# Convolution stage: modulation shift moved into projection biases, first weights requested in another order

### What does this kernel compute?

```python
m = jax.nn.silu(cvec) @ w + b                    # 6 vectors of 1024: shift, scale, gate, ...
h = _rmsnorm(x, norm_pre) * (1.0 + scale) + shift
u = h @ w_in                                     # 1024 -> 3*512 + 2*512
gate_b = u[..., :512]
gate_c = u[..., 512:1024]
xa = u[..., 1024:1536]
ub = u[..., 1536:] + cf_b_in
ya = gate_b * _depthwise_conv(gate_c * xa, sc_w)               # width 3
z = ub[..., :512] * jax.nn.sigmoid(ub[..., 512:])
z = _depthwise_conv(z, cf_dw_w) + cf_dw_b                      # width 31
z = jax.nn.silu(_layernorm(z, cf_ln_g, cf_ln_b))
out = jnp.concatenate([ya, z], axis=-1) @ w_out + b_out
```

### Which lines change?

The shift is no longer added to the normalised block of layer 0's input: `pre` writes the scaled chunks straight to `HB`. The shift vector is copied to a bf16 tile `shc` instead; TensorE multiplies it, as two columns (latent, context), with each slice of `cw1` and `cw2`, and VectorE writes the products, with `cf_b_in` where it belongs, to `bcv`. From there they enter as per-partition biases: in the sigmoid and product of the first projection, and in the copy and the products of the second. In step 0 TensorE makes the four scale groups first, then the sums of block 0 and the banks of `ci` 0 and 1, then the four shift groups, and the sums of block 1 stand behind `ci` 3. GpSimd requests `cw1[0]` and `cw1[1]` between the scale and the shift groups. SyncE's program is unchanged.

```diff
 PAIRS_DONE = {0: (0,), 1: (1, 2), 2: (3,), 3: (4, 5), 4: (6,), 5: (7,)}
-ADA_FIRST = (4, 5, 6, 7, 0, 1, 2, 3)
+ADA_SCALE = (4, 5, 6, 7)
+ADA_FIRST = ADA_SCALE + (0, 1, 2, 3)
 ADA_SLOTS = {0: (8, 9), 1: (10, 11), 2: (12,), 7: (13, 14), 8: (15, 16), 9: (17,), 10: (18,), 11: (19, 20), 12: (21, 22), 13: (23,)}
 TAP_SLOTS = {0: (4, 5), 1: (6, 7), 2: (8, 9), 3: (10, 11)}
...
@@ -583,6 +588,10 @@
             return awbz[(ng - 13) % 5], awz_ld[(ng - 13) % 5]
         return awbl, awl_ld
 
+    def unshifted(no):
+
+        return jobs[no][2] in ((0, 0),)
+
     def h_out(no, c):
 
...
@@ -639,7 +646,7 @@
 
     def ada_ring(l, ng):
 
-        return (ba if ng < ADA_EARLY else bp) if l else b4 if ng < 8 else bd
+        return (ba if ng < ADA_EARLY else bp) if l else ba if ng < 4 else b4 if ng < 8 else bd
 
     def ada1_slot(ng):
 
...
@@ -806,18 +813,42 @@
 
         pe.wait_ge(*cs_ok.at("ctx"))
         pe.wait_ge(*const_ok.at("all"))
-        for i_, ng in enumerate(ADA_FIRST):
+        for ng in ADA_SCALE:
             for _ in ada(0, ng):
                 pass
-            if i_ == 5:
-                for c in range(0, 8, 2):
-                    sums(0, 1, c)
+        for c in range(0, 8, 2):
+            sums(0, 1, c)
+
+        def glu_bias(ci):
+
+            b = ba.take(("cb", ci), cbv, ci)
+            for u in ba.free:
+                pe.wait_ge(*u[0].at(u[1]))
+            pe.wait_ge(*shc_ok.at(0))
+            for half in range(2):
+                for kc in range(8):
+                    i = pe.matmul(ps[b][:, 2 * half:2 * half + 2], cw1[ci][:, kc, half * 128:(half + 1) * 128], shc[:, kc, :],
+                                  start=(kc == 0), stop=(kc == 7))
+            i.then_inc(*cbm.inc(ci))
+
+        def conv3_bias(ci):
+
+            b = b4.take(("cb3", ci), cbv, ("3", ci))
+            for u in b4.free:
+                pe.wait_ge(*u[0].at(u[1]))
+            for j3 in range(3):
+                for kc in range(8):
+                    i = pe.matmul(ps[b][:, 2 * j3:2 * j3 + 2], cw2[ci][:, kc, j3 * 128:(j3 + 1) * 128], shc[:, kc, :],
+                                  start=(kc == 0), stop=(kc == 7))
+            i.then_inc(*cbm.inc(("3", ci)))
 
         for k in range(CONV_STEPS):
             key = jobs[k][0]
             for ci in range(4):
                 if k == 0:
                     pe.wait_ge(*cw1_ld[ci].at(0))
+                    if ci >= 2:
+                        glu_bias(ci)
                 for half, who in ((0, "a"), (1, "s")):
                     b = bz.take((who, ci, k), zg, (ci, k))
                     for u in bz.free:
@@ -825,12 +856,18 @@
                     for q, (gt, grp, lt, n, v) in enumerate(conv_h(k)):
                         for kc in range(8):
                             if ci == 0 and half == 0 and q == 0:
-                                pe.wait_ge(*(nhd if kc % 2 else nh).at((key, kc)))
+                                pe.wait_ge(*nt.at((key, kc)))
                             i = pe.matmul(ps[b][:, 256 * q:256 * q + n], cw1[ci][:, kc, half * 128:(half + 1) * 128],
                                           HB[grp][:, kc, lt:lt + n], start=(kc == 0), stop=(kc == 7))
                     i.then_inc(*cin.inc((who, ci, k)))
-                    if k + 1 < CONV_STEPS and (ci, half) in ((0, 1), (1, 0)):
-                        for c in (4, 6) if ci else (0, 2):
+                    if (k, ci, half) == (0, 1, 1):
+                        for ng in ADA_FIRST[4:]:
+                            for _ in ada(0, ng):
+                                pass
+                        glu_bias(0)
+                        glu_bias(1)
+                    if k + 1 < CONV_STEPS and (ci, half) in (((0, 1), (1, 0)) if k else ((3, 0), (3, 1))):
+                        for c in (4, 6) if (half == 0) == (k > 0) else (0, 2):
                             sums(k + 1, 1, c)
 
         def conv3_in(ci, k):
...
             if n_ < 20:
                 if k == 0:
                     pe.wait_ge(*cw2_ld[ci].at(0))
+                    conv3_bias(ci)
                 conv3_in(ci, k)
             for y in Y_STEPS[k]:
...
@@ -1202,7 +1240,7 @@
                 squares(no, 1, 2 * i, xblk[no % 2][:, 2 * i:2 * i + 2, :n])
             yield from k.till("r1")
             rstd(no, 1)
-            for c in range(8):
+            for c in range(0 if unshifted(no) else 8):
                 yield from k.till("mod", c)
                 modulate(no, c)
 
...
@@ -1269,26 +1307,29 @@
 
             if k:
                 act.wait_ge(*zg.at((ci, k - 1)))
+            act.wait_ge(*cbv.at(ci))
             act.wait_ge(*cin.at(("s", ci, k)))
-            act.activation(tmpf[ci][:], ps[bz.of[("s", ci, k)]], AF.Sigmoid, bias=cv("cfbin", 4 + ci), scale=1.0
+            act.activation(tmpf[ci][:], ps[bz.of[("s", ci, k)]], AF.Sigmoid, bias=bcv[:, 4 + ci, k // 4:k // 4 + 1], scale=1.0
                            ).then_inc(*cact.inc(("s", ci, k)))
 
         squares_in(0)
         rstd(0, 1)
-        for c in range(0, 8, 2):
-            modulate(0, c)
         for k in range(CONV_STEPS):
             more = k + 1 < CONV_STEPS
+            if k == 0:
+                for ci in range(4):
+                    gate(ci, 0)
+                    if ci == 1:
+                        squares_in(1)
+                rstd(1, 1)
+                continue
             if more:
                 squares_in(k + 1)
             gate(0, k)
             if more:
                 rstd(k + 1, 1)
-                modulate(k + 1, 0)
             gate(1, k)
             gate(2, k)
-            for c in (2, 4, 6) if more else ():
-                modulate(k + 1, c)
             gate(3, k)
 
         def evacuate31(g):
...
+                act.wait_ge(*cbv.at(("3", ci)))
+                act.activation(tmpf[n_ % 2][:], ps[b4.of[("gc", ci, k)]], AF.Identity, bias=bcv[:, 9 + 3 * ci, k // 4:k // 4 + 1], scale=1.0).then_inc(*cact.inc(("gc", ci, k)))
             for y in Y_STEPS[k]:
                 if n_ >= 3:
                     cy = ci - 1 if k == 0 else ci
                     if len(y_hist) >= 2:
                         act.wait_ge(*yaw.at(y_hist[-2]))
                     act.wait_ge(*cin.at(("gb", cy, y)))
-                    act.activation(tmpf[2 + len(y_hist) % 2][:], ps[b4.of[("gb", cy, y)]], AF.Copy).then_inc(*cact.inc(("gb", cy, y)))
+                    act.activation(tmpf[2 + len(y_hist) % 2][:], ps[b4.of[("gb", cy, y)]], AF.Identity, bias=bcv[:, 8 + 3 * cy, y // 4:y // 4 + 1], scale=1.0).then_inc(*cact.inc(("gb", cy, y)))
                     y_hist.append((cy, y))
             for g in (DW_SLOTS[n_] if n_ < 6 else ()):
                 evacuate31(g)
...
@@ -1520,16 +1562,17 @@
             if c == 0:
                 dve.wait_ge(*nrs.at((key, 1, "exp")))
                 dve.wait_ge(*mod_ok.at((l, "A", s, 1)))
+            if unshifted(no):
+                x, r = xblk[no % 2][:, c, :n], nrs_of(no, 1)[:, :n]
+                if sub_layer is None and v:
+                    x, r = (t.rearrange("p (q n) -> p q n", q=2) for t in (x, r))
+                dve.scalar_tensor_tensor(h_out(no, c), x, A_(l, s, c, v), r, ALU.mult, ALU.mult).then_inc(*nt.inc((key, c)))
+                return
             if len(pre_hist) >= 4:
-                dve.wait_ge(*pre_hist[-4][0].at(pre_hist[-4][1]))
-            by_dve = sub_layer is None and c % 2
-            pre_hist.append((nhd if by_dve else nh, (key, c)))
+                dve.wait_ge(*nh.at(pre_hist[-4]))
+            pre_hist.append((key, c))
             dve.scalar_tensor_tensor(ntmp[c % 4][:, :n], xblk[no % 2][:, c, :n], A_(l, s, c, v), nrs_of(no, 1)[:, :n],
                                      ALU.mult, ALU.mult).then_inc(*nt.inc((key, c)))
-            if by_dve:
-                dve.wait_ge(*nt.at((key, c)))
-                dve.tensor_scalar(h_out(no, c), h_in(no, c), B_(l, s, c, v), None, ALU.add
-                                  ).then_inc(*nhd.inc((key, c)))
 
         def norm(no, plan):
             k = Clock(plan)
...
@@ -1644,16 +1687,37 @@
         for g in range(4):
             taps(g)
         dve.wait_ge(*c_ld.at("all"))
-        for ng in ADA_FIRST:
+        for ng in ADA_SCALE:
             for _ in ada(0, ng):
                 pass
         for c in range(8):
             pre(0, c)
+        for ng in ADA_FIRST[4:]:
+            for _ in ada(0, ng):
+                pass
+        dve.wait_ge(*mod_ok.at((0, 3, 1)))
+        dve.tensor_copy(shc[:], mod[:, 0, 0:8, :]).then_inc(*shc_ok.inc(0))
+
+        def glu_bias(ci):
+
+            dve.wait_ge(*cbm.at(ci))
+            for half in range(2):
+                dve.tensor_scalar(bcv[:, 4 * half + ci, :], ps[ba.of[("cb", ci)]][:, 2 * half:2 * half + 2], cv("cfbin", 4 * half + ci), None, ALU.add
+                                  ).then_inc(*cbv.inc(ci))
+
+        def conv3_bias(ci):
+
+            dve.wait_ge(*cbm.at(("3", ci)))
```

(48 more changed lines are left out.)

### What does the profiler show before the change?

How to read it: one execution, slowest core, us unless ns; L and a number is a source line. 1 busy time by engine, 2 the same in 40 slices (tenths; PEclk the granted TensorE clock), 3 DMA queues, 4 the chain that set the end, 5 groups by cost and what they waited for, 6 DMA issues and landing times.

```text
span 2567.3 us, 38740 instructions; the slowest of 8 cores (2551.9 to 2567.3 us)
## 1 busy us (share of the span) xinstructions
PE 2355.7 (92%) x12912; PEld 1181.2 (46%) x13144; DVE 1125.8 (44%) x1664; ACT 1322.7 (52%) x1820; POOL 180.9 (7%) x258
## 2 busy tenths in 40 slices
PE   2889997899999999888799999999898999999997
PEld 1355543455555554544333333333344455555544
DVE  3623645732005412667255676666555621034213
ACT  2633446531125524557699999999755511133122
POOL 1000000000000000234200000000000000000000
PEclk8999999999999999999899999999999999999999
DMA  9372453774236751731321000001225733436522
GB/s 201 97 133 45 113 115 107 181 158 79 43 60 129 162 108 53 172 76 44 68 50 34 1 1 1 1 1 34 54 94 157 185 62 59 80 85 165 118 46 99
DMA packets 105356, 222.83 MB, mean 87 GB/s; under 512 B 15824, under 2 KB 38704, under 8 KB 104784
## 3 DMA queue, kind: packets, MB, share of 16 engines
q0 software_dynamic: 28640, 109.77, 24.8%
q1 hardware_dynamic: 76528, 110.58, 13.3%
HBM read 278.07 MB, written 43.06 MB: 125 GB/s over the span
## 4 chain that ended last, share of the span: by engine, by line
PE 79%; ACT 6%; DVE 6%; issue 5%; DMA 3%; SPq 0%; POOL 0%; ACTq 0%; DVEq 0%; POOLq 0%
PE psum L776 28%; PE psum L1091 10%; PE psum L1109 9%; PE psum L797 7%; PE psum L748 7%; PE psum L730 4%; PE psum L689 3%; PE psum L843 2%; PE psum L1033 1%; DVE ntmp L1911 1%; PE psum L854 1%; PE psum L885 1%; DMA xblk<-x 1%; DMA awb<-ada_w 1%; ACT nsqA L1156 1%
## 5 line engine op out<-in xcount | busy, mean ns | idle before, releaser
L776 PE MATMUL psum<-HB,wgu 128*128 128x512 bf16 (+1 forms) x4144 | 769.8, 344 | 4.4 <-issue 0.2
L1483 ACT ACTIVATE pT<-psum 128x1024 bf16<-128x1024 f32 (+1 forms) x608 | 561.8, 999 | 47.8 <-PE psum L1091 42.6
L776 PEld LDWEIGHTS psum<-HB,wgu 128*128 128x128 bf16 x4224 | 413.5, 98 | 349.1 <-issue 6.0
L1597 DVE TENSOR_TENSOR actb<-psum,tmpf 128x512 bf16<-128x512 f32 (+1 forms) x264 | 159.0, 602 | 676.7 <-PE psum L776 598.7
L1247 ACT ACTIVATE tmpf<-psum 128x512 f32<-128x512 f32 (+1 forms) x264 | 137.0, 522 | 410.6 <-PE psum L776 410.3
L1911 DVE RECIPROCAL ntmp<-psum 64x512 f32<-64x512 f32 x80 | 268.4, 3355 | 153.0 <-PE psum L1109 138.4
L748 PE MATMUL psum<-actb,wdb 128*128 128x512 bf16 (+1 forms) x1041 | 194.3, 343 | 0.8
L797 PE MATMUL psum<-actb,wdb 128*128 128x512 bf16 (+1 forms) x1040 | 189.9, 343 | 1.5 <-DVE actb L1597 0.7
L1109 PE MATMUL psum<-pT,VG 128*128 128x512 bf16 (+1 forms) x601 | 177.6, 376 | 4.8 <-DVE QG L1922 4.3
L1091 PE MATMUL psum<-HB,KM 96*128 96x512 bf16 (+1 forms) x608 | 176.9, 372 | 3.9 <-issue 1.7
L1091 PE MATMUL psum<-QG,KG 128*128 128x512 bf16 (+1 forms) x588 | 174.7, 376 | 5.9 <-ACT pT L1483 2.6
(11 more groups left out here) (244 smaller groups left out, 2259.5 us busy)
## 6 DMA issues: line engine op xcount, KB each, us to landing
wgu<-wgu POOLq DMA_DIRECT2D x88, 512.0 KB, 6.3
x_scr<-xblk SPq DMA_DIRECT2D x12, 2048.0 KB, 8.0
xblk<-x_scr SPq DMA_DIRECT2D x12, 2048.0 KB, 11.9
wdb<-wdn POOLq DMA_DIRECT2D x32, 704.0 KB, 8.8
xblk<-x SPq DMA_DIRECT2D x9, 2048.0 KB, 13.4
awby<-ada_w POOLq DMA_DIRECT2D x16, 512.0 KB, 5.1
y<-xblk SPq DMA_DIRECT2D x4, 2048.0 KB, 9.2
awb<-ada_w POOLq DMA_DIRECT2D x13, 512.0 KB, 22.6
```

Source lines behind the costliest of these rows:

```text
L776: i = pe.matmul(ps[b][:, :n], wgu[s][:, kc, half * 128:(half + 1) * 128], HB[gi][:, kc, lt:lt + n], start=(kc == 0), stop=(kc == 7))
L1483: act.activation(pT[u % 4][:, :, :n], psum[:, b:b + 2, :n], AF.Exp, scale=0.125 if HEADS[j][0] == "g" else 96.0 ** -0.5).then_inc(*pe_x.in ...
L1597: dve.tensor_tensor(actb[:, hc, lt:lt + n], ps[ffn_bank(l, gi).of[("u", l, hc, gt)]][:, :n], tmpf[t_i % 4][:, :n], ALU.mult).then_inc(*hid ...
```

### What were the times without the change?

| what | us |
|---|---|
| median of 3 runs (2570.1 to 2576.29) | 2571.72 |
| profiled execution, its own time | 2568.98 |
| its span, slowest core (2) | 2567.3 |
| TensorE busy in the span | 2355.7 (92%) |
| VectorE, ScalarE busy | 1125.8, 1322.7 |
| L829, first projection, TensorE: 379 matmuls, busy | 82.5 |
| the same, idle just before them | 19.1 |
| chain that ended last: TensorE share | 79% |

### Faster or slower?

The kernel needs nearly the same time, 0.38% less.

The changed kernel takes 2564.09 us (median of 6 runs), the kernel before 2573.46 us beside it. The ratio is 0.9962 with a 95% interval of 0.9947 to 0.9976, so about 9.8 us are gained, where 13.7 us had been forecast. Some executions of either kernel are slowed by a lower clock on four or all eight cores; the ratios leave them out, which the medians do not, so gains are taken from ratios.

A forecast was written before the change was run, and what follows sets the result against it. Where the change acts, transfers bound the start, then TensorE waits for normalised input. Steps (12 us) and start (about 8) less exchange (2), bias matmuls (3.3) and waits (about 1): net 13 to 14 us, 2558 us, range 2549 to 2568.

The forecast's parts named there:

- shorter steps of the first projection: Projection steps: removing four VectorE shifts, a ScalarE shift and the last lag saves roughly 3.7 us a step, 12 us in all.
- The start: Step 0 not waiting for shift weights, second block again at about 57 us: step 1's first banks come about 8 us earlier.
- The exchange: Before the third stage: bulk weight loads hold the exchange back, taking perhaps 2 us off its some 18 us earlier start.
- The bias work of the third stage: 24 small matmuls for each of four slices give back 3.3 us, plus about 1 us of waits for the written bias.
- The strongest way to the other side: Late issue puts the second block at 74 us, step 1 begins some 8 us later, total about 2573 us; slower: 0.05.

### Why the direction was right and the sum too large

**The main cause of the gain: shorter steps of the first projection.** The prediction said that taking the shift off the block removes four VectorE additions of 0.49 us, a 0.72 us ScalarE shift ahead of the gate and a last ScalarE lag from the path from the row sums to the next step, 3.7 us a step and 12 us in all. The mechanism was right and its sum incomplete. The period fell from 20.55 to 16.05 us on the mean of the cores, and the stretch from the sums in step 1 to the end of the first stage from 74.7 to 59.6 us, a gain of 15.1 us. With the bias in place and the order of the start as before, the kernel took 2560.55 us, ratio 0.9943: the bias half makes the whole gain. Of the 4.5 us a step only 2.9 are waits that TensorE no longer has (3.2 us a step before, 0.29 after): with the chain shortened, TensorE itself sets the period, so not all of the 3.7 us could be had. The other 1.6 us, and 6.2 of the 15.1 in all, are the same matmuls at a higher granted clock (0.88 to 1.00 before, 0.99 to 1.00 after), a term that the prediction put at nothing. The waits and the clock go together in most traces: four variants of the changed kernel worked these steps, from 85 us on, at 1.00 on all their cores, and the kernel before with its later weight loads held back at 0.85 to 1.00. But that the waits bring the lower clock is not shown, since in the changed kernel with those loads held back two cores worked the steps at 0.90 to 0.92 with waits under 1 us in all.

**The start gained nothing; this step of the prediction failed.** It held that step 0 would no longer wait for the shift weights, that the second input block would land at about 57 us although issued later, and that step 1 would then begin about 8 us earlier. Measured, the sums in step 1 came at 80.8 us instead of 81.0. Step 0 did begin earlier, at 38.0 us instead of 44.4 on the mean of the cores, but nothing of it was left by step 1. The block's issue hangs on the fifth modulation group, which TensorE reached at 52.5 us on the core read, not 46, as the 32 matmuls ahead of it took 12.48 us; the block was seen at 61.0 us instead of 57.7. The reciprocal root and the eight scalings (5.39 us) now stand behind step 0 instead of under it, and TensorE waited 3.9 us for the first scaling (0.3 us with the start put back). And TensorE was slow in this part: on the same core the granted clock was 0.62 in those 32 matmuls, 0.74 between 51 and 64 us and 0.52 between 75 and 84 us, where 1.00 is 2.4 GHz and 0.50 the lower level of 1.2 GHz; ahead of the first stretch it had waited 3.87 us, ahead of the last 3.91 us. Issuing the block one group earlier gave back 1.2 us, putting the whole start back 2.3 us. So the order of the start, the second half of the change, brought no gain.

**The exchange took more than the 2 us allowed.** The 2 us were an allowance, taken from no row. Of 15.4 us gained by the end of the first stage 9.5 were left at the start of the third. TensorE waited 9 to 11 us for the last latent exchange on all eight cores (mean 9.9); in the kernel before one core had waited 11.4 us for it, five 3.0 to 3.7 and two not at all. The exchange shares its bandwidth with weight loads: 200 GB/s moved in that stretch with the DMA engines full. With the last 1.5 MB of projection weights and the 2 MB of output weights held until both exchanges had landed, the wait was 1.5 us on the mean of the cores, at most 3, and the changed kernel took 2557.76 us (ratio 0.9927, about 9 us more gained than by the change alone); the same hold brought the kernel before 5.7 us (ratio 0.9978). Without that contention the change is worth about 13 us, so by the ratios about 3 us of its worth went there, a difference that their intervals do not secure; at the end of the third stage it is 4.8 us (10.4 gained with the hold in both kernels, 5.6 without). That SyncE's and GpSimd's transfers meet is also what the Trainium skill states ("DMA: Bandwidth & Descriptors", section "Issuing engines are not separate DMA queues": transfers started by different engines "interleave" on the same 16); the trace agrees, since holding GpSimd's loads cut the wait for SyncE's exchange from 9.9 to 1.5 us. With the hold placed at the latent exchange alone the loads met the context exchange, which cost 7.4 us on the core read, and nothing was gained.

**The bias work of the third stage was costed about right, but not by the right parts.** I had put 3.3 us for 96 small matmuls and 1 us for waits; the stage grew by 3.9 us (168.7 to 172.6). Each group of 24 small matmuls delays what follows by 0.60 us (from 141.58 to 142.18 us in the kernel with the loads held), so the four cost 2.4 us, where 3.3 had been put. ScalarE's evacuations with a bias operand went from 584 to 676 ns, and TensorE's waits for them from 3.7 to 4.5 us, which is 0.9 us before rounding. The slower beginning behind the longer exchange wait is about 0.5 us: with the loads held in both kernels the stage grows by 3.4 us (167.7 to 171.1) instead of 3.9. Leaving the matmuls out shortened the stage by 1.0 us only: on one core 1.8 us had been saved after three of their four groups (133.28 to 131.51 us from the stage's start), and then the same 2 us wait on ScalarE was followed by 32 matmuls in 5.17 us instead of 3.65; so it went on five of the eight cores, against one in the changed kernel. The Trainium skill ("ScalarE: Activation LUTs", section "What ACT_TABLE_LOAD costs") gives about 93 ns for each per-partition operand; the trace agrees, with 92 ns, though the function changed with it, from `Copy` to `Identity`.

**The strongest way to the other side did not come.** It had the second block land at 74 us because it was issued late. It was seen at 61, as the weights had mostly been loaded by then and the block had the engines to itself: on the core read, issued at 53.10 us, it reached ScalarE 11.2 us later and not 27.5, and the 2.05 MB that moved from 53 to 63 us all belonged to SyncE's queue.

**The sum, term by term.** The steps gave 15.1 us where 12 had been put, the start 0.2 where 8, the exchange took 5.9 where 2, the bias work 3.9 where about 4.3. That is 5.6 us at the third stage's end in the profiled pair against the 13.7 of the forecast; that the timed gain, 9.8 us, came as near to it as it did is in part luck, since the missing start was made up in part by the clock in the steps, which had not been counted on.

**What stays open.** The profiled pair shows 5.6 us at the third stage's end and 4.3 us in the total, the timed runs 9.8 us. The profiled execution of before was 4.0 us quicker than the mean of the timed ones beside the change, that of after 1.5 us slower, which makes up the difference in the total; in which stage the others differ was not seen, since only one execution of each kernel was traced. What brings the granted clock down in the steps is open as well. And of the small matmuls' 2.4 us only 1.0 came back when they were left out: 0.8 us went, on the mean of the cores, into the 32 slower matmuls behind the 2 us wait, the remaining 0.6 us are not explained.

### What carries over to other kernels?

An additive term that a linear layer follows can leave the elementwise chain and come back as a bias of the layer's outputs; it pays where that chain, and not TensorE, sets the period of a step, and the gain is read from all waits of the step and from the clock its matmuls run at, not from the removed instructions alone (here 2.9 us a step in waits and 1.6 us in faster matmuls). Before moving work of an engine ahead of other work, look for waits in other programs that hang on its order: here a 2 MB load was tied to the fifth small group and slipped by 20 us on the mean of the cores (30.4 to 50.4 us), and the work that makes its block ready moved out from under the matmuls that had covered it. When a stage gets shorter, look at the transfers at its end: bulk loads that nobody needs soon should wait for all the small exchanges that the next stage waits for, or the wait only changes its place.

### What did the runs show of the hardware that I had not expected?

- The same wait does not always cost the same. Behind a wait of 2.1 us 32 matmuls of 256 columns took 3.65 us on seven cores and 5.32 us on one; in a kernel whose TensorE instructions up to there differ only by 72 small matmuls they took 3.65 us on three cores and 5.2 to 5.3 us on five. An edit that saves 2 us of TensorE's work can lose much of it in the clock.
- A wait of 9.71 us before a stage is followed by sixteen matmuls in 6.30 us against 3.61 without the wait, so another 2.7 us come with it; over the ten us from the end of the wait the granted clock was 0.69, against 1.00 without the wait.
- Short waits go with a lower clock, and may cost more than they last. Steps with 3.2 us of waits in 20.55 us ran at a granted clock of 0.88 to 1.00, the same steps in 16.05 us with 0.29 us of waits at 0.99 to 1.00 on all eight cores; the matmuls alone were 1.6 us a step shorter. The waits are not shown to be the only cause: two cores of a variant with the same short waits worked at 0.90 to 0.92.
